# Router on the unnormed residual, norm moved behind it, relative vector on ScalarE's queue, other jumps between experts

**Profile.** The page is one execution under the profiler, slowest core; times in us unless marked ns, Lnnn a source line. Parts: engine busy times, 40 slices in busy tenths (PEclk is TensorE's granted clock), DMA queues, the critical chain, the costliest instruction groups (busy, mean ns, idle before and its releaser), DMA issues.

```text
span 1385.6 us, 17181 instructions
## 1 busy us (share of the span) xinstructions
PE 1295.1 (93%) x7266; PEld 690.3 (50%) x7266; DVE 360.1 (26%) x911; ACT 266.9 (19%) x487; POOL 101.6 (7%) x31
## 2 busy tenths in 40 slices
PE   7989999999989999999998899998998999999996
PEld 6989998778453333333333343433442433433432
DVE  4587457324341010210101010210110210101203
ACT  4442336440021111111111111111110111111111
POOL 2034651100400000000000000000000000000000
PEclk9999999799999999999999999999999999999999
DMA  8565322167689999999999989999996999999994
GB/s 283 109 157 146 122 77 78 61 182 234 246 325 381 394 413 416 416 418 418 417 418 416 414 339 415 417 418 416 417 408 239 385 417 417 412 388 416 422 417 175
DMA packets 112880, 452.29 MB, mean 326 GB/s; under 512 B 14441, under 2 KB 42345, under 8 KB 79497
## 3 DMA queue, kind: packets, MB, share of 16 engines
q1 hardware_dynamic: 112776, 450.89, 83.4%
q10 hardware_dynamic: 2, 0.01, 0.0%
HBM read 448.26 MB, written 2.62 MB: 325 GB/s over the span
## 4 chain that ended last, share of the span: by engine, by line
PE 64%; DMA 21%; DVE 8%; POOL 3%; issue 2%; ACT 2%; SPq 0%; ACTq 0%; DVEq 0%
DMA w1s<-w_dram 20%; PE bank L1388 20%; PE bank L1400 11%; PE bank L1463 4%; PE bank L1364 4%; PE bank L1829 3%; PE bank L1624 2%; PE bank L1467 2%; PE bank L1626 2%; PE bank L1625 2%; PE bank L1837 2%; POOL w_lo L355 2%; PE bank L1336 2%; DVE arena L989 1%; PE bank L1475 1%
## 5 line engine op out<-in xcount | busy, mean ns | idle before, releaser
L1388 PE MATMUL bank<-w1s,arena 128*64 128x512 f32 x1312 | 297.1, 604 | 16.7 <-DMA w1s<-w_dram 14.5
L989 DVE TENSOR_SCALAR arena<-bank 128x256 f32<-128x256 f32 x64 | 24.2, 420 | 804.3 <-PE bank L1388 666.2
L1388 PEld LDWEIGHTS bank<-w1s,arena 128*64 128x64 f32 x1312 | 93.7, 139 | 204.6 <-issue 167.7
L580 ACT ACTIVATE arena<-arena 128x256 f32<-128x256 f32 x64 | 23.9, 416 | 526.4 <-DVE arena L989 526.4
L1624 PE MATMUL bank<-hT_hi,w_hi 128*128 128x256 f32 x400 | 118.2, 295 | 6.0 <-DVE w_lo L355 4.0
L1388 PE MATMUL bank<-w1s,consts 128*64 128x512 f32 x480 | 107.3, 594 | 13.2 <-DMA w1s<-w_dram 13.2
L1625 PE MATMUL bank<-hT_lo,w_hi 128*128 128x256 f32 x400 | 115.6, 289 | 0.0
L1626 PE MATMUL bank<-hT_hi,w_lo 128*128 128x256 f32 x400 | 115.5, 289 | 0.0
L1400 PE MATMUL bank<-gh,arena 128*64 128x512 f32 x512 | 114.1, 596 | 0.5 <-ACT arena L587 0.5
L1400 PE MATMUL bank<-w2s,arena 128*64 128x512 f32 x512 | 113.6, 595 | 0.5 <-ACT arena L587 0.5
L1364 PE MATMUL bank<-arena,h 128*128 128x192 f32 x512 | 90.5, 331 | 1.0 <-DVE arena L935 0.9
(11 more groups left out here) (276 smaller groups left out, 1209.0 us busy)
## 6 DMA issues: line engine op xcount, KB each, us to landing
w1s<-w_dram SPq DMA_DIRECT2D x128, 2048.0 KB, 20.9
w2s<-w_dram SPq DMA_DIRECT2D x32, 2048.0 KB, 18.7
gh<-w_dram SPq DMA_DIRECT2D x32, 2048.0 KB, 16.9
raw_w<-w_in_dram SPq DMA_DIRECT2D x24, 1024.0 KB, 5.2
w1s<-wo_dram SPq DMA_DIRECT2D x2, 2048.0 KB, 15.4
raw_w<-w_in_dram SPq DMA_DIRECT2D x8, 256.0 KB, 4.4
w1s<-wb_dram SPq DMA_DIRECT2D x1, 2048.0 KB, 7.9
w1s<-wc_dram SPq DMA_DIRECT2D x2, 1024.0 KB, 10.2
```

The costliest lines, as they stand in the source:

```text
L989: V.tensor_scalar(gm[:, 256 * k:256 * k + 256], ka[:, 256 * k:256 * k + 256], 7.0, None, ALU.min).then_inc(sm["g_clamped"], 1)
L1388: ins = mm(o, lhsT=tokens(2 * j + k), rhs=w1s[:, s, 2048 * k + c:2048 * k + c + cols], start=False, stop=j == W1C - 1 and k == 1, skip_gro ...
```

**Timings so far.**

| what | us |
|---|---|
| median of 3 runs (1377.78 to 1385.6) | 1378.69 |
| the profiled execution's own time | 1387.42 |
| its span in the profile | 1385.6 |
| TensorE busy (93% of the span) | 1295.1 |
| VectorE busy (26%) | 360.1 |
| ScalarE busy (19%) | 266.9 |

**Reference program.**

```python
h = layer_norm(DEEPNORM_ALPHA * h + mix, ln1_g, ln1_b)       # h: 256 x 1024
logits = (h @ w_router + b_router).astype(F32)               # 256 x 32
top_val, top_idx = lax.top_k(logits, TOP_K)                  # TOP_K = 4
top_w = jax.nn.softmax(top_val, axis=-1)
for e in range(N_EXPERTS):                                   # 32
    hidden = xt @ w1[e] + b1[e]                              # w1[e]: 1024 x 2048
    ...
    out = out + comb[:, e:e + 1] * (act @ w2[e] + b2[e])     # w2[e]: 1024 x 1024
h = layer_norm(DEEPNORM_ALPHA * h + out, ln2_g, ln2_b)
```

**Patch.** The norm is (r - mean) * rstd * g + b for a residual r, so the logits are rstd * (r @ (g * w_router) - mean * sum(g * w_router)) + sum(b * w_router) + b_router. The router matmul now takes the transposed residual and the weights times g (`gwr`); the two sums over rows come from one matmul with ones (`lnW`) and two reductions. g and b come by columns (`gb`), in a transfer of 4-byte elements on ScalarE's queue. The matmuls of router 0 lie in the middle of mix11. VectorE norms half 0 between the residuals of half 1, and half 1 after its routing; the gathers wait for both. The relative vector's store is issued by ScalarE and no longer by the weights' queue, which loads the last norm's rows behind w2 of expert 1. A wide expert goes on to a wide one by a taken jump, and to a narrow one through a short block with an unconditional jump; TensorE's hint at the end of a wide expert is gone.

```diff
-    jobs += ["mix00", "mix01", "mix10", "h1T00", "h1T01", "mix11", "router0", "h1T10", "h1T11", "router1", "rank", "count"]
+    jobs += ["mix00", "mix01", "lnW", "mix10", "h1T00", "h1T01", "router0", "mix11", "h1T10", "h1T11", "router1", "rank", "count"]
@@ sync
-                if n == 7:
-                    sp.wait_ge(sm["relvec_sb"], 1)
-                    sp.dma_start(rel_d[:, :, :], relv.rearrange("h (o c) -> h o c", o=1).broadcast_to([8, P, 384])).then_inc(rel_out, 16)
...
-            sp.wait_ge(sm["ln_used"], 2)
-            load_ln(2)
             sp.wait_ge(sm["mask_ready"], 2)
             load_w2(1, 0)
             load_w2(1, 1)
+            sp.wait_ge(sm["ln_used"], 2)
+            load_ln(2)
@@ scalar (and alike vector: dve_back)
-                    act.br_cmp(count, SLOTS, on_true=f"act_narrow{e + 1}", on_false=f"act_wide{e + 1}", comp_op="IS_LE")
+                    act.br_cmp(count, SLOTS, on_true=f"act_wide{e + 1}", on_false=f"act_back{e}", comp_op="IS_GT")
+                    nc.switch_bb(f"act_back{e}", parent=entry)
+                    act.br(f"act_narrow{e + 1}")
...
-            act.sem_inc(sm["relvec_sb"], 1)
+            act.dma_start(rel_d[:, :, :], relv.rearrange("h (o c) -> h o c", o=1).broadcast_to([8, P, 384])).then_inc(rel_out, 16)
+            act.dma_start(gb.rearrange("p (n k) -> p n k", n=2), lnp[2:4, :].rearrange("n (k p) -> p n k", p=P),
+                          allow_slow_non_contiguous=True).then_inc(wr_in, 16)
...
             for t in range(ST):
-                deviation(1, t)
+                wait_fill(act, f"mix{t}1")
+                if t == 0:
+                    deviation(1, 0)
                 for hh in range(2):
                     ...
+            deviation(1, 1)
@@ vector
-                moments(1, t, residual)
+            def residual(t, q):
+                job = f"mix{t}{q}"
+                v = h[:, t, 512 * q:512 * q + 512]
+                signal(V.scalar_tensor_tensor(v, v, ALPHA, bank(job), ALU.mult, ALU.add), drained[BANK[job]], sm["r_ready"])
+                link(V.bn_stats(stats[:, t, q, :], v))
...
+            def norm(t):
+                for hh in range(2):
+                    wait_fill(dve, f"h1T{t}{hh}")
                 centre(1, t)
                 scale(1, t)
...
+            def route(t):
                 j = f"router{t}"
-                signal(V.tensor_tensor(lg[:, t, :], bank(j)[:, 0:NE], rowp[:, R_BR:R_BR + NE], ALU.add), drained[BANK[j]])
+                link(V.scalar_tensor_tensor(lg[:, t, :], neg_sum, mv[:, t, 0:1], bank(j)[:, 0:NE], ALU.mult, ALU.add))
+                dve.sem_inc(drained[BANK[j]], 1)
+                link(V.scalar_tensor_tensor(lg[:, t, :], lg[:, t, :], rstd[:, t:t + 1], beta_r, ALU.mult, ALU.add))
...
+            V.tensor_tensor(gwr, wr, gb[:, 0:8]..., ALU.mult)
+            signal(V.tensor_tensor(bwr, wr, gb[:, 8:16]..., ALU.mult), sm["gwr_ready"])
+            residual(0, 0)
+            residual(0, 1)
+            moments_end(0)
...
+            residual(1, 0)
+            invert(1, 0)
+            norm(0)
+            route(0)
+            residual(1, 1)
+            moments_end(1)
+            invert(1, 1)
+            route(1)
+            norm(1)
@@ tensor
-                    pe.reg_alu(*((wide_next, count, SLOTS) if wide else (narrow, count, SLOTS)), op=ALU.is_gt if wide else ALU.is_le)
+                    pe.reg_alu(narrow, count, SLOTS, op=ALU.is_le)
...
-                    test = pe.br_cmp(count, SLOTS, on_true=f"pe_narrow{e + 1}", on_false=f"pe_wide{e + 1}", comp_op="IS_LE")
-                    test.branch_hint(place, wide_next)
+                    pe.br_cmp(count, SLOTS, on_true=f"pe_wide{e + 1}", on_false=f"pe_back{e}", comp_op="IS_GT")
+                    nc.switch_bb(f"pe_back{e}", parent=entry)
+                    pe.br(f"pe_narrow{e + 1}")
...
-                    if job == "h1T10":
-                        keep_warm(open_bank(job), 4)
...
                     for k in range(DC):
+                        if job == "mix11" and k == DC // 2:
+                            router(0)
                         ins = mm(b[:, :], lhsT=mxT[:, k, t * P:(t + 1) * P], rhs=w[:, k, :], start=k == 0, stop=k == DC - 1)
...
+                elif job == "lnW":
+                    pe.wait_ge(sm["gwr_ready"], 1)
+                    close(job, mm(open_bank(job), lhsT=ones, rhs=weights_in, start=True, stop=True))
+                elif job == "router1":
+                    keep_warm(open_bank(job), 1)
+                    router(1)
...
+            pe.wait_ge(sm["h_ready"], 4 * ST)
             gather(0, 0)
             gather(0, 1)
```

More of the change, by code:

```diff
@@ L208, in build @@
         arena = sb("arena", [P, 13, 1024])
-        small = sb("small", [P, 272])
+        small = sb("small", [P, 288])
         relw = sb("relw", [33, 8])
@@ L275, in build @@
         actTz = arena[:, 10, 768:1024].rearrange("p (f c) -> p f c", f=8)
+        weights_in = arena[:, 6, 432:944]
+        gwr, bwr = (weights_in[:, 256 * n:256 * n + 256].rearrange("p (k e) -> p k e", k=DC) for n in range(2))
+        neg_sum, beta_r = (arena[:, 12, 16 + 32 * n:48 + 32 * n] for n in range(2))
         comb = arena[:, 6, 0:64].rearrange("p (t e) -> p t e", t=2)
@@ L300, in build @@
         esk = col(192, 216).rearrange("p (n k) -> p n k", n=6)
+        gb = col(272, 288)
         eps5, eps6, scratch = col(216, 217), col(217, 218), col(218, 219)
@@ L334, in build @@
         dve_step, act_step, pool_step = sem("dve_step"), sem("act_step"), sem("pool_step")
-        names = ("ones_ready spread b1_rounded b1_split hT0_ready hT_split hi_ready pad_zero relvec_sb "
-                 "ln_used var_ready sd_ready h_ready hT_ready bgate conv_in conv_out silu_done sq_ready l2_sd "
-                 "l2_ready beta_ready aa_ready expu g_ready gcs_ready egc_ready dmin dexp at_ready qk_ready "
+        names = ("ones_ready spread b1_rounded b1_split hT0_ready hT_split hi_ready pad_zero "
+                 "ln_used var_ready sd_ready h_ready r_ready gwr_ready hT_ready bgate conv_out silu_done sq_ready l2_sd "
+                 "l2_ready beta_ready aa_ready expu g_ready gcs_ready egc_ready dmin dexp qk_ready "
                  "kb_ready vb_ready mst_ready t_ready u_ready p1_ready qd_ready cq_ready cv_ready bconv bcent bsq "
@@ L895, in centre, with invert @@
                     n_dve[0] += 1
+            def invert(k, t):
+                dve.wait_ge(sm["sd_ready"], ST * k + t + 1)
+                link(V.reciprocal(rstd[:, t:t + 1], rstd[:, t:t + 1]))
             def scale(k, t):
@@ L899, in scale @@
                 dve.wait_ge(dve_step, n_dve[0])
-                dve.wait_ge(sm["sd_ready"], ST * k + t + 1)
-                link(V.reciprocal(rstd[:, t:t + 1], rstd[:, t:t + 1]))
+                if k != 1:
+                    invert(k, t)
                 for q, v in enumerate(halves):
@@ L1028, in _ @@
                 if e + 1 < NE:
-                    dve.br_cmp(count, SLOTS, on_true=f"dve_narrow{e + 1}", on_false=f"dve_wide{e + 1}", comp_op="IS_LE")
+                    dve.br_cmp(count, SLOTS, on_true=f"dve_wide{e + 1}", on_false=f"dve_back{e}", comp_op="IS_GT")
+                    nc.switch_bb(f"dve_back{e}", parent=entry)
+                    dve.br(f"dve_narrow{e + 1}")
                 else:
@@ L1144, in _ @@
                 dve.sem_inc(drained[BANK[j]], 1)
-                signal(V.tensor_tensor(at[:, 4 * t:4 * t + 4, :], at[:, 4 * t:4 * t + 4, :], dt_[:, 4 * t:4 * t + 4, :], ALU.mult), sm["at_ready"])
+                signal(V.tensor_tensor(at[:, 4 * t:4 * t + 4, :], at[:, 4 * t:4 * t + 4, :], dt_[:, 4 * t:4 * t + 4, :], ALU.mult))
             normed("Q", qT, 128 ** -0.5)
@@ L1273, in _, with moments_end @@
                 merge("A", 0, q)
[L1274 to L1277, removed]
-                moments(1, t, residual)
+            def residual(t, q):
[3 more added lines that the diff above has]
+                link(V.bn_stats(stats[:, t, q, :], v))
+            def moments_end(t):
+                signal(V.bn_aggr(mv[:, t, :], stats[:, t, :, :].rearrange("p a b -> p (a b)")), sm["var_ready"])
+            def norm(t):
+                for hh in range(2):
+                    wait_fill(dve, f"h1T{t}{hh}")
                 centre(1, t)
@@ L1283, in _ @@
             io = consts[:, C_IOTA0:C_IOTA0 + NE]
-            for t in range(ST):
+            def route(t):
                 j = f"router{t}"
-                signal(V.tensor_tensor(lg[:, t, :], bank(j)[:, 0:NE], rowp[:, R_BR:R_BR + NE], ALU.add), drained[BANK[j]])
+                link(V.scalar_tensor_tensor(lg[:, t, :], neg_sum, mv[:, t, 0:1], bank(j)[:, 0:NE], ALU.mult, ALU.add))
+                dve.sem_inc(drained[BANK[j]], 1)
+                link(V.scalar_tensor_tensor(lg[:, t, :], lg[:, t, :], rstd[:, t:t + 1], beta_r, ALU.mult, ALU.add))
                 link(V.max(top[:, t, :], lg[:, t, :]))
@@ L1294, in _ @@
```

(51 more changed lines are left out.)

**Outcome.** New time over old: 1.0041, so close to no change.

The changed kernel takes 1389.87 us (median of 22 runs, 1382.09 to 1394.32), the kernel before 1385.68 us (22 runs, 1373.27 to 1388.4). The ratio is 1.0041 with a 95% interval of [1.0024, 1.0059]: slower by 0.4%. The profiled execution spans 1390.5 us (1385.6 before).

What follows compares the result with a forecast made beforehand. After the mixer the kernel was taken as a race between weight transfers and TensorE. Gains of 0.4 (router), 0.5 (relative vector) and 2 us (jumps), taken as 3, gave 1376 us, range 1367 to 1385.

Steps and rivals of the forecast that it cites:

- The sum: Whole kernel: gains of 0.4 (router), 0.5 (relative vector) and 2 us (jumps), taken as 3 us, giving 1376 us.
- store and strided transfer: Relative vector's store leaving the weight queue earlier: gain 0 to 1 us, less the strided 4-byte transfer's cost; 0.5 in total.
- the slower case: Dropped hint costs 6.2 us at about three wide-to-narrow returns, strided transfer delays projections some us: 1394 us; over 1% slower 0.04.
- The router: Between mixer and first gather: work leaves the chain, mostly returning as half 1's norm; gather near 388.7 for 389.1, gain 0.4 us.
- The jumps: Between experts: an unhinted jump through a short block might shorten the 6.2 us wide-to-narrow wait; 2 us taken.
- the feared way to slower: At about three returns from wide to narrow experts, the dropped hint makes each pay 6.2 us where TensorE is behind.
- the transfers set the pace: Over long stretches of the experts transfers are full while TensorE has gaps; before them only expert 0's start counts.

**Why the prediction was wrong.**

The kernel was forecast at 1376 us, 0.2% faster, between 1367 and 1385 us. It took 1389.87 us, 0.4% slower (1.0041, [1.0024, 1.0059]).

**The base.** The sum took its 3 us off 1378.69 us, a median of three runs. The 22 runs of the same kernel beside the changed one have a median of 1385.68 us: its times lie in two groups (1372 to 1380 and 1382 to 1391 us), and two of the three runs had been in the lower. So 7.0 of the 13.9 us between 1376 and 1389.87 belong to the base and to no step. The direction was wrong on either base.

**Main cause.** ScalarE issues the relative vector's store of 1.5 MB (0.81 us) and right behind it, on the same queue, the 8 KB transfer of g and b. The second issue holds ScalarE for 11.7 us, from 45.7 to 57.4 us, while VectorE and TensorE wait for its next copy. With the small transfer moved to SyncE's queue in a later pause, and router, norm, store and jumps unchanged, the kernel took 1377.7 us, 0.9971 of the kernel before ([0.9941, 1.0002]); with it at the kernel's start on ScalarE's queue, 1376.5 us, 0.9966 ([0.9935, 0.9997]). Both intervals lie below that of the changed kernel. With router and norm of before, the small transfer behind the store raised the ratio from 0.9981 to 1.0022; these two intervals overlap, but the trace has a hold of 11.8 us again, and the first output matmul 9.7 us later. By these ratios the pair of transfers is worth 0.4% to 0.75%, 6 to 10 us.

**The step that failed: store and strided transfer.** The prediction put the move of the store at a gain of 0 to 1 us, "less whatever the strided 4-byte transfer costs beside it", and gave that cost no number in the likeliest case; in the slower case it named the strided transfer and some us at the projections, but as the transfer's own price. It wasn't: alone beside the store on the other queue the transfer took 0.40 us to issue, and in 256 pieces instead of 2,048 behind the store it took 11.6. Both transfers that were issued right behind that store, this one and a weight load, were held. The trace of the kernel before had it: in SyncE's timeline the weight load behind the store took 9.46 us to issue, where the median of the 24 such loads is 0.37:

```profile
44.56 0.87 SPq L436 DMA_DIRECT2D relative_vector<-lngb  x1
45.63 9.46 SPq L402 DMA_DIRECT2D raw_w<-w_in_dram  x1
```

There it held a queue whose next load was due only at 70.6 us. Moving the store and putting a transfer behind it moved the hold to an engine that VectorE and TensorE wait for. The Trainium skill, DMA: Bandwidth & Descriptors, section Rules for kernel authors, says that spreading transfers over issuing engines only saves the sequencer's issue time; the traces agree, and show that this time can be 9 to 12 us. The Trainium skill, Perfetto Trace Analysis, section DMA Instruction — HWDGE (DVE, Sync), has the recorded issue last until all descriptors are generated, with the DMA engines starting early where more are generated than the buffer takes. The traces agree that the issue and the data's movement are two things: behind the store the small transfer landed 34.7 us after the start of its issue, 23 us after the hold had ended; beside the store it landed after 7.9 us. That the hold is a wait for room behind the store's descriptors would fit this, but no run shows it.

**The router: a gain of 0.4 us was forecast, a loss of 0.8 us measured.** From the first output matmul to the first gather the traces of all five kernels with the old router have 42.4 us, all three with the new one 43.1. The mechanism was right: what was taken from behind mix11, the last output matmul, comes back as the matmuls of router 0 and of the sums ahead of its end (2.7 us later) and as the norm of half 1 ahead of the ranks (3.0 us); behind mix11 11.9 us pass for 13.8. Three sizes were short, 1.2 us together. Mix11 was to end 2.3 us later and ended 2.7 us later, as the sums' matmul runs as two instructions and puts off the next job by 0.86 us and not 0.4. The top four start 1.04 us after the logits are first read, where it was 0.33: there are two operations now, and VectorE waits 0.5 us for the result of the first. The norm took 3.0 us for 2.9.

**The jumps: 2 us forecast, about 2 us measured, but not where it was sought.** The 6.2 us wait at one return from a wide expert to a narrow one is 6.8 us now, and 6.1 to 6.8 in the five other kernels with the new jumps. What went is a pause of 2.0 us and a lower clock in the first layer behind the last wide expert. The two traces with the old jumps have the pause (2.0 and 2.15 us), the six with the new ones don't; from that return to the end the two take 176.7 and 177.4 us, the six 174.2 to 175.1. The times are too close to show it: with the store moved and the new jumps alone the ratio was 0.9981, [0.9948, 1.0015]. Whether the hint, the direction of the jumps or the place of the blocks made the pause wasn't tried. The Trainium skill, Runtime: NRT & Kernel Launch, section Instruction fetch mechanics, says that a taken jump out of the fetched window waits for its page; the waits of 6.1 to 6.8 us that nothing visible ends would fit that, but no run shows what they wait for. That the dropped hint would cost 6.2 us each time, the feared way to slower, didn't come true: waits of 0.5 us at the other returns became 0.7. One more wait for nothing visible, near 780 us, is 3.9 us before and 2.6 now, but 2.2 in the other trace with the old jumps, so it isn't put down to the jumps.

**What was right, and what only came out alike.** For most of the first half of the experts the transfers set the pace (DMA share 1.02 in both traces, TensorE with gaps), as forecast. But a later start of expert 0 doesn't settle the end. A first gather 4.3 us later ended in a span 4.9 us longer only because the lag grew to 8.8 us by 789 us and shrank again. And the kernel with the old router, the new jumps and both transfers starts its first gather at 393.31 us, where the changed one has 393.41, and ends 6.4 us earlier (1384.1 for 1390.5); 5.7 of these are there by 789 us.

**What stays open.** The loss against the kernel before is smaller than the hold, and that kernel's own times differ by as much: 43 of its 74 executions take 1382 us or more. The profiled one of these lost 7.5 us between 218 and 282 us, at a clock down to 0.64, against an execution of the same kernel with one 0.4 us issue added, whose clock was 0.83 to 1.00 between 250 and 280. The two kernels that have the change but not the hold stayed within 1372 to 1381 us in all 24 runs. Whether that is the change's doing, and why, wasn't tried; so their 0.3% below the kernel before isn't put down to router, store or jumps. Nor was it tried whether the new router costs more than its 0.8 us in the experts behind it, as the 6.4 us between two traces that begin them together would have it; the ratios, 1.0041 and 1.0022 with overlapping intervals, don't show it.

**What to carry to other kernels.**

Before a transfer is moved to another engine's queue, read in the queue's own timeline how long the issue behind it took; if anything is issued behind it on the new queue, the engine there will be held for as long, and an engine that computes can't afford to wait as SyncE can. Here the 8 KB transfer cost 0.4 us to issue on an empty queue and 11.7 us right behind the store: on a computing engine's queue, issue it ahead of such a store or much later. A forecast in absolute time needs a sound base: a median of three runs of a kernel whose times lie in two groups was 7 us off. And work that is moved from behind a matmul to ahead of it is only worth the difference: here 1.9 us gained behind, the returning norm included, against 2.7 us added ahead.

**What the runs showed of the hardware.**

- An issue behind the 1.5 MB store held its engine for 9.5 to 9.7 us (SyncE, weight load of 1 MB) and 11.6 to 11.8 us (ScalarE, 8 KB), in 2,048 pieces and in 256 alike. Meanwhile an issue on the other engine's queue took 0.37 to 0.40 us: the hold is that of one queue.
- A 1 MB weight load beside this store lands late on either queue: 36.0 us after the start of its issue behind the store on the same queue, 32.2 us with the store on the other; the median of such loads is about 5 us.
- Size alone doesn't make the hold: of two 2 MB loads issued back to back by SyncE neither took over 0.51 us.
- The transfer of 4-byte elements made 2,064 more packets on its queue (3098 for 1034), as the Trainium skill's DMA: Bandwidth & Descriptors, section Rules for kernel authors, has it (one descriptor per element where the last dimension is strided), and yet took only 0.40 to 0.58 us to issue and 5.7 to 9.2 us to land where no store stood ahead.
- Two identical VectorE multiplications of 128x256, back to back, took 0.46 and 2.10 us; during the second GpSimd was in a cast of 2.09 us.
